# Gated attention's result with tokens on the partitions: squared and scaled there, then turned

**Profile.** The page is one execution under the profiler, slowest core; times in us unless marked ns, Lnnn a source line. Parts: engine busy times, 40 slices in busy tenths (PEclk is TensorE's granted clock), DMA queues, the critical chain, the costliest instruction groups (busy, mean ns, idle before and its releaser), DMA issues.

```text
span 1553.2 us, 17854 instructions
## 1 busy us (share of the span) xinstructions
PE 1484.7 (96%) x7266; PEld 1193.7 (77%) x7266; DVE 696.3 (45%) x1129; ACT 624.8 (40%) x1162; POOL 135.4 (9%) x74
## 2 busy tenths in 40 slices
PE   6999989999999999999999997999879999999998
PEld 5878767666677788888888886877668888888886
DVE  5444423546532654332323345487634434334343
ACT  7334322565532464321313235455764423223222
POOL 0101110110001201010100101000000001000100
PEclk9999999999999999999999998999989999999999
DMA  6331222011121614222323212232101323133221
GB/s 214 102 109 56 80 108 82 28 42 54 55 68 59 226 55 136 96 95 82 109 81 121 83 55 83 82 109 68 41 28 60 119 80 122 61 102 108 89 74 54
DMA packets 38275, 135.02 MB, mean 87 GB/s; under 512 B 4897, under 2 KB 5281, under 8 KB 37937
## 3 DMA queue, kind: packets, MB, share of 16 engines
q1 hardware_dynamic: 38192, 133.88, 26.3%
HBM read 131.76 MB, written 2.10 MB: 86 GB/s over the span
## 4 chain that ended last, share of the span: by engine, by line
PE 87%; DVE 5%; ACT 5%; issue 2%; DMA 1%; SPq 0%; POOL 0%; DVEq 0%; ACTq 0%
PE bank L1201 12%; PE bank L1203 12%; PE bank L1202 12%; PE bank L1253 9%; PE bank L1255 9%; PE bank L1254 9%; PE bank L1234 3%; PE bank L1236 3%; PE bank L1235 3%; PE bank L1437 1%; PE bank L1463 1%; PE bank L1220 1%; PE bank L1222 1%; PE bank L1221 1%; PE bank L1449 1%
## 5 line engine op out<-in xcount | busy, mean ns | idle before, releaser
L1201 PE MATMUL bank<-h_hi,w_hi 128*128 128x512 f32 x848 | 333.7, 394 | 0.8 <-DVE cat L2453 0.8
L1202 PE MATMUL bank<-h_hi,w_lo 128*128 128x512 f32 x848 | 330.9, 390 | 0.0
L1203 PE MATMUL bank<-h_lo,w_hi 128*128 128x512 f32 x848 | 330.7, 390 | 0.0
L1558 ACT ACTIVATE w_hi<-w_raw 128x1024 fp32r<-128x1024 f32 (+2 forms) x227 | 229.8, 1034 | 250.5 <-PE bank L1255 192.6
L2003 DVE TENSOR_TENSOR w_lo<-w_raw,w_hi 128x1024 fp32r<-128x1024 f32 (+1 forms) x182 | 228.5, 1267 | 185.2 <-ACT w_hi L1558 185.1
L2495 POOL TENSOR_TENSOR w_lo<-w_raw,w_hi 128x1024 fp32r<-128x1024 f32 (+2 forms) x45 | 108.3, 2406 | 1043.5 <-ACT w_hi L1558 1043.5
L1201 PEld LDWEIGHTS bank<-h_hi,w_hi 128*128 128x128 f32 x848 | 159.6, 188 | 36.9 <-issue 2.9
L1203 PEld LDWEIGHTS bank<-h_lo,w_hi 128*128 128x128 f32 x848 | 159.6, 188 | 33.5
L1202 PEld LDWEIGHTS bank<-h_hi,w_lo 128*128 128x128 f32 x848 | 159.6, 188 | 32.4 <-issue 0.2
L1253 PE MATMUL bank<-w_hi,f_hi 128*128 128x512 f32 x432 | 168.2, 389 | 0.0
L1255 PE MATMUL bank<-w_lo,f_hi 128*128 128x512 f32 x432 | 168.1, 389 | 0.0
(11 more groups left out here) (256 smaller groups left out, 2039.3 us busy)
## 6 DMA issues: line engine op xcount, KB each, us to landing
w_raw<-in_wstream SPq DMA_DIRECT2D x224, 512.0 KB, 3.3
x<-in_x SPq DMA_DIRECT2D x8, 512.0 KB, 7.6
w_k<-in_w_k SPq DMA_DIRECT2D x1, 2048.0 KB, 8.3
w_v<-in_w_v SPq DMA_DIRECT2D x1, 2048.0 KB, 8.8
w_raw<-in_wstream SPq DMA_DIRECT2D x8, 256.0 KB, 2.9
out<-acc SPq DMA_DIRECT2D x8, 256.0 KB, 2.1
w_raw<-in_wstream SPq DMA_DIRECT2D x2, 444.0 KB, 4.2
con<-in_constants SPq DMA_DIRECT2D x1, 712.0 KB, 10.0
```

The lines of the kernel that those rows point to most:

```text
L1201: self.nc.tensor.matmul(o, hi[:, j, cols], in_hi[:, j, :], start=(j == 0), stop=False)
L1202: self.nc.tensor.matmul(o, lo[:, j, cols], in_hi[:, j, :], start=False, stop=False)
L1203: done = self.nc.tensor.matmul(o, hi[:, j, cols], in_lo[:, j, :], start=False, stop=(j == nk - 1))
L1558: return self.nc.scalar.activation(out, in_, function, **how)
```

**Timings so far.**

| what | value |
|---|---|
| median of 3 runs | 1556.28 us (1555.81 to 1558.77) |
| profiled execution | 1555.0 us, its span 1553.2 us |
| TensorE matmul busy | 1484.7 us, 96% of the span |
| VectorE, ScalarE, GpSimd busy | 45%, 40%, 9% |
| chain that ended last | 87% on TensorE |
| mean of a state update on VectorE (128x256) | 480 ns |
| granted clock, 204 to 214, 214 to 226, 226 to 240 us | 0.93, 0.92, 1.00 of full speed |
| TensorE busy in those stretches | 6.85 of 10, 12.00 of 12, 11.60 of 14 us |

**Reference program.**

```python
attn = jnp.where(causal, jnp.einsum('bhncd,bhnsd->bhncs', qe, ke), 0.0)   # within a chunk
o = jnp.einsum('bhncs,bhnse->bhnce', attn, vh)
upd = jnp.einsum('bhncd,bhnce->nbhde', kd, vh)
_, s_prev = lax.scan(step, init, (decay, upd))         # state = decay * state + upd
o = o + jnp.einsum('bhncd,nbhde->bhnce', qe, s_prev)
o = o * lax.rsqrt(jnp.mean(o * o, axis=-1, keepdims=True) + RMS_EPS) * norm_g
...
return o * jax.nn.silu(r)
```

**Patch.** Each result bank now holds two tiles of 128 tokens x 256 value features instead of 128 features x 512 tokens. The scores are the stationary operand, the values and the states the moving one, 256 columns wide; a state product writes 64 of the partitions. ScalarE's square sums over the row as it goes. VectorE scales the rows into the buffer of the head's keys; TensorE turns eight 128 x 128 tiles of them, and VectorE takes those out of PSUM with the gain. A head has ten steps instead of nine: the first result now stands before the second group of state updates, a step for the turn comes last, and FILLS has other places.

```diff
-FILLS = [(1, 3, 6), (1, 4), (1, 4), (0, 2, 4)]
+FILLS = [(1, 4, 8), (1, 8), (1, 8), (1, 4, 8)]
...
+def gla_rows(k, h):
+
+    return k.qkd[:, h % 2, 1:3, :].rearrange("p a (b e) -> p (a b) e", e=DV)
...
-        for g in range(2):
-            self.gla_update(h, g)
-            yield
-            self.gla_state(h, g)
-            yield
-        for j in range(2):
-            self.gla_out(h, j)
-            yield
+        self.gla_update(h, 0)
+        yield
+        self.gla_state(h, 0)
+        yield
+        self.gla_update(h, 1)
+        yield
+        self.gla_out(h, 0)
+        yield
+        self.gla_state(h, 1)
+        yield
+        self.gla_out(h, 1)
+        yield
         self.gla_norm(h)
+        yield
+        self.gla_turn(h)
         yield
... TensorE
     def gla_out(self, h, j):
-        bank = self.take("core", ("o", h, j), ("o_normed", 2 * h + j + 1))
+        bank = self.take("core", ("o", h, j), ("o_scaled", 4 * h + 2 * j + 2))
         self.wait_ge("attn_made", h + 1)
-        e0 = DV * h + P * j
-        for p in range(TT):
-            self.nc.tensor.matmul(bank[:, P * p:P * p + P], k.v_gla[:, p, e0:e0 + P], k.junk[:, P * p:P * p + P],
-                                  start=(p == 0), stop=False, skip_group_check=True)
-        for n in range(1, NCH):
+        for p in (2 * j, 2 * j + 1):
+            self.nc.tensor.matmul(bank[:, DV * (p % 2):DV * (p % 2) + DV], k.junk[:, P * p:P * p + P],
+                                  k.v_gla[:, p, DV * h:DV * (h + 1)], start=(p % 2 == 0), stop=False,
+                                  skip_group_check=True)
+        for n in range(max(4 * j, 1), 4 * j + 4):
+            p, r = n // 2, CHUNK * (n % 2)
             self.wait_ge("state_made", 7 * h + n)
-            m = self.nc.tensor.matmul(bank[:, CHUNK * n:CHUNK * (n + 1)], k.states[:, n - 1, P * j:P * j + P],
-                                      k.qkd[:, h % 2, 0, CHUNK * n:CHUNK * (n + 1)], start=False,
-                                      stop=(n == NCH - 1), skip_group_check=True)
+            m = self.nc.tensor.matmul(bank[r:r + CHUNK, DV * (p % 2):DV * (p % 2) + DV],
+                                      k.qkd[:, h % 2, 0, CHUNK * n:CHUNK * (n + 1)], k.states[:, n - 1, :], start=False,
+                                      stop=(n % 4 > 1), skip_group_check=True)
         m.then_inc(k.sem["o_raw"], 1)

-    def gla_norm(self, h):
-        bank = self.take("core", ("o_sumsq", h), ("o_rs", 2 * h + 1))
-        self.wait_ge("o_squared", 2 * h + 2)
+    def gla_turn(self, h):
+        rows = gla_rows(k, h)
         for j in range(2):
-            m = self.nc.tensor.matmul(bank[:, :], k.C("ones"), k.qkd[:, h % 2, 1 + j, :], start=(j == 0), stop=(j == 1))
-        m.then_inc(k.sem["o_sumsq"], 1)
+            bank = self.take("core", ("o_t", h, j), ("o_normed", 2 * h + j + 1))
+            self.wait_ge("o_scaled", 4 * h + 4)
+            for p in range(TT):
+                m = self.nc.tensor.transpose(bank[:, P * p:P * p + P], rows[:, p, P * j:P * j + P], k.C("ident"))
+            m.then_inc(k.sem["o_turned"], 1)
... ScalarE
     def gla_out(self, h, j):
-        self.act(k.qkd[:, h % 2, 1 + j, :], self.bank("o", h, j)[:, :], ACT.Square).then_inc(k.sem["o_squared"], 1)
+        for p in (2 * j, 2 * j + 1):
+            self.act(gla_rows(k, h)[:, p, :], self.bank("o", h, j)[:, DV * (p % 2):DV * (p % 2) + DV], ACT.Square,
+                     accum_out=k.stat[:, 0, h % 2, p:p + 1]).then_inc(k.sem["o_squared"], 1)
     def gla_norm(self, h):
-        rs = k.qkd[:, h % 2, 0, :]
-        self.wait_ge("o_sumsq", h + 1)
-        self.act(rs, self.bank("o_sumsq", h)[:, :], ACT.Ln, bias=k.C("eps")[:, 0:1],
-                 scale=1.0 / DV).then_inc(k.sem["o_rs"], 1)
+        total, log, out = k.stat[:, 0, h % 2, :], k.stat[:, 0, 2, :], k.stat[:, 0, 3 + h % 2, :]
+        self.wait_ge("o_squared", TT * h + TT)
+        self.act(log, total, ACT.Ln, bias=k.C("eps")[:, 0:1], scale=1.0 / DV).then_inc(k.sem["o_rs"], 1)
         self.wait_ge("o_rs", 2 * h + 1)
-        self.act(rs, rs, ACT.Exp, scale=-0.5).then_inc(k.sem["o_rs"], 1)
+        self.act(out, log, ACT.Exp, scale=-0.5).then_inc(k.sem["o_rs"], 1)
... VectorE
     def gla_norm(self, h):
         self.wait_ge("o_rs", 2 * h + 2)
+        for p in range(TT):
+            self.nc.vector.tensor_scalar(gla_rows(k, h)[:, p, :],
+                                         self.bank("o", h, p // 2)[:, DV * (p % 2):DV * (p % 2) + DV],
+                                         k.stat[:, 0, 3 + h % 2, p:p + 1], None, ALU.mult).then_inc(k.sem["o_scaled"], 1)
+
+    def gla_turn(self, h):
         for j in range(2):
-            self.nc.vector.scalar_tensor_tensor(k.o_gla[:, 2 * h + j, :], self.bank("o", h, j)[:, :],
-                                                k.V("gla_norm_g", j), k.qkd[:, h % 2, 0, :], ALU.mult,
-                                                ALU.mult).then_inc(k.sem["o_normed"], 1)
+            self.wait_ge("o_turned", 2 * h + j + 1)
+            self.nc.vector.tensor_scalar(k.o_gla[:, 2 * h + j, :], self.bank("o_t", h, j)[:, :], k.V("gla_norm_g", j),
+                                         None, ALU.mult).then_inc(k.sem["o_normed"], 1)
```

More of the change, by code:

```diff
@@ L204 @@
 load_alpha zeroed alpha_done gate_dve gate_act attn_raw attn_made kd_turned kd_rows_made upd_done state_made o_raw
-o_squared o_sumsq o_rs o_normed r_sig og_made gate_exp gate_d load_w1k load_w1v load_pek load_pev load_w2k load_w2v
+o_squared o_rs o_scaled o_turned o_normed r_sig og_made gate_exp gate_d load_w1k load_w1v load_pek load_pev load_w2k load_w2v
 v4_zero pad_zero win_made fold_made part_raw part_made hid_raw hid_exp hid_made cmp_kv kc_made v4_made pc_zero cmp_raw cmp_dve cmp_exp pc_turned pc_t_made
@@ L909 @@
     gla_begin = gla_gate_in = gla_gate_sum = gla_gate_exp = gla_attn = gla_kd = gla_update = gla_state = nothing
-    gla_out = gla_norm = load_w1_k = compression_begin = cmp_windows = cmp_hidden = cmp_fold = cmp_silu = cmp_project = nothing
+    gla_out = gla_norm = gla_turn = load_w1_k = compression_begin = cmp_windows = cmp_hidden = cmp_fold = cmp_silu = cmp_project = nothing
     nsa_begin = cmp_score = cmp_softmax = cmp_turn = cmp_value = key_score = key_prob = key_weigh = nothing
@@ L2143, in gla_norm @@
         self.wait_ge("o_rs", 2 * h + 2)
+        for p in range(TT):
[3 more added lines that the diff above has]
+    def gla_turn(self, h):
+        k = self.k
         for j in range(2):
-            self.nc.vector.scalar_tensor_tensor(k.o_gla[:, 2 * h + j, :], self.bank("o", h, j)[:, :],
-                                                k.V("gla_norm_g", j), k.qkd[:, h % 2, 0, :], ALU.mult,
-                                                ALU.mult).then_inc(k.sem["o_normed"], 1)
+            self.wait_ge("o_turned", 2 * h + j + 1)
+            self.nc.vector.tensor_scalar(k.o_gla[:, 2 * h + j, :], self.bank("o_t", h, j)[:, :], k.V("gla_norm_g", j),
+                                         None, ALU.mult).then_inc(k.sem["o_normed"], 1)
     def nv_out(self, n, i, t):
```

**After the run.** Faster: a run takes 0.87% less time than it did.

The changed kernel took 1543.66 us (median of 4 runs, 1542.09 to 1544.70) against 1556.2 us (median of 4): a ratio of 0.9913, 95% interval 0.9895 to 0.9931. The profiled execution took 1543.56 us, its span 1541.8 us, 11.4 us less than the span before.

The account below looks back on a forecast made before the run. TensorE was taken to bound the kernel, busy almost all of the gated-attention stretch. Work saved 7.5 us plus waits removed 9 minus waits added 6 gave about 10 us less: 1546 us, range 1540 to 1553.

Parts of the forecast that it names:

- The term of TensorE's work: All four attention heads: summing products replaced by transposes and state products overlapping, about 7 to 8 us saved, 7.5 in the sum.
- the product with ones: Each head's summing product for the norm, 1.98 us, goes; with eight transposes coming instead, 0.8 us saved.
- The guess that the passes overlap: State products, 14 passes of 256 columns per head, overlap because outputs lie in alternating partition halves; about 1.1 us saved.
- The term of the waits added: Heads 1 and 2: second half of the states queues on VectorE behind evacuation and split; about 3 us each, 6 in all.
- VectorE's extra scaling: VectorE's added scaling of rows in the heads was to be hidden; no time was charged for it.
- The term of the waits removed: Waits of TensorE around the heads' norm, turned keys, states and scores go; together some 9 us.
- The wait for kd_rows: Last head: a tile between the turn of kd and the updates ends this 3.15 us wait and half-speed matmuls, another 2 us.
- the 0.7 us behind the squares: Three heads: the summing product's 0.7 us wait goes, as a linear tile separates the last product from what needs the norm.
- the wait for the states: TensorE's existing wait for states: about 1 us of it was to go.
- the wait of 1.4 us before the scores: Wait ahead of the scores: 1 us of it was to go.
- The strongest way to the other side: Heads: no overlap of state products, both new waits drop the clock, all gain given back, 1560 us; slower overall given 0.04.

**Why the prediction was right.**

The prediction was 1546 us, range 1540 to 1553, faster with 0.87; measured were 1543.7 us, 12.5 us less (ratio 0.9913, interval 0.9895 to 0.9931). It was a sum over the stretch of the attention heads: 7.5 us of TensorE's work saved, 9 us of its waits removed, 6 us of waits added, so about 10 us less.

**The main cause.** Most of the gain is the last attention head: its new tile order joined to the new layout. From that head's scores to the second compression product (the first work of the sparse attention) the traces show 48.1 us before and 39.5 us after, 8.6 of the 11.4 us between the two spans. TensorE idled 5.5 us there before (3.15 us for kd_rows, the turned keys that ScalarE copies out of PSUM, 1.6 us for the states, 0.7 us for the squares) and 0.2 us after; its busy time fell from 42.6 to 39.3 us, the cheaper products and the end of the matmuls at half clock (granted clock 0.96 before, 1.00 after). The two parts need each other: with only the last head's three fill tiles moved, in the old layout, this stretch took 45.4 us, with the new layout in the old order 47.5 us.

**Neither part does it alone.** The layout with the old order took 1563.4 us (ratio 1.0040), slower than before; the new order in the old layout 1547.8 us (0.9911); both, with the states ahead of the first result, 1538.2 us (0.9881). The layout makes TensorE's work less and the way from the last result to the turn longer, through squares, logarithm, exponential and four scalings. With the old order no tile of other work stands in between in three heads, and in head 0 its evacuation and a split come ahead of the scalings; the turn waits 13.7 us in the four heads.

**The term of TensorE's work, 7.5 us: right in kind, somewhat too large.** With the same tile order and full clock, heads 1 and 2 cost 33.3 and 33.2 us of TensorE in the old layout and 31.6 us in the new: 1.6 to 1.7 us a head, not 1.9. The transposes were priced at 1.2 us for eight and took 0.87; the product with ones was priced at 1.98 us and took 1.72 where nothing held it up. Eight state passes take 1.01 us where the states are ready. In the last head they take 2.03 us, as TensorE follows the states that VectorE makes 0.5 us apart, so the state products save nothing there: all 14 of that head take 3.0 us, as they did before. For four heads that comes to about 6 us, an estimate. The guess that the passes overlap was tested by writing them all to one half of the partitions: eight took 1.87 us. The Trainium skill, page "TensorEngine Tiling (Array Packing)", section "Overview", gives up to 2 times as the theoretical speedup where a dimension is at most 64, as the 64 weight columns are here. 1.87 to 1.01 us is 1.85 times, so the trace agrees.

**The term of the waits added, 6 us: right.** In heads 1 and 2 the second group of states comes behind the evacuation (1.19 us) and the split (1.22 us) of a tile, while TensorE stands before the second result for 1.4 to 1.5 us and then takes the states at their pace. With the states put ahead of the first result, these heads took 32.2 and 31.6 us instead of 34.9 and 34.6, 5.7 us less together, and the kernel 1538.2 us instead of 1543.7. So in these two heads the change loses more than its layout brings there (68.2 us before, 69.5 after). That VectorE's extra scaling is hidden was right: no wait for the turn is left.

**The term of the waits removed, 9 us: about the right size, one item wrong.** The wait for kd_rows, its half clock, the 0.7 us behind the squares in three heads and the wait for the states went as forecast, the last with 1.6 us and not 1. But the wait of 1.4 us before the scores is that of head 0, ahead of everything that the change touches, and it stands unchanged in every trace. And a wait of 0.6 us for kd_rows came in head 1, which was not forecast.

**How much of the hit is luck.** The forecast 10 us were to come in the heads. Between the first scores and the second compression product the two traces show 155.4 us before and 149.4 after, 6.0 us less. That pair is unfair to the change, since head 0 ran at a granted clock of 1.00 before and 0.92 after; against a second trace of the kernel before, with 0.92 there too, it is 158.6 to 149.4, 9.2 us less. So the sum held for the heads at like clock. The rest of the measured gain, 5.1 us between the two traces, came from a part for which the forecast had nothing. That the two together ended inside the range is in part luck.

**What was not forecast: the part behind the heads.** From the second compression product to the end, with the same instructions, the span left is 1303.9 us before and 1298.8 us after. These 5.1 us lie almost whole in some 100 us, from 460.7 to 562.0 us before and from 454.4 to 551.1 us after, cut here at the same VectorE instructions in both. Before:

```profile
460.70:511.70 51.00, 48.42 (x206) 39.29 (x205) 18.56 (x18) 17.19 (x23) 6.89 (x4) 0.97 0.27 86
...
535.30:562.00 26.70, 23.91 (x108) 19.58 (x107) 10.75 (x26) 14.30 (x42) 2.46 (x1) 0.94 0.34 123
```

After:

```profile
454.40:503.50 49.10, 46.52 (x204) 37.94 (x203) 18.85 (x18) 17.31 (x23) 6.73 (x4) 1.00 0.27 88
...
527.20:551.10 23.90, 22.72 (x108) 18.50 (x107) 10.71 (x25) 14.24 (x43) 2.48 (x1) 1.00 0.36 132
```

The first stretch is 1.9 us shorter at a granted clock of 1.00 instead of 0.97, the second 2.8 us at 1.00 instead of 0.94. The second holds the place where TensorE turns the first rows of the feed-forward input, first before, then after:

```profile
546.30 1.24 PE L1284 MATMUL bank<-con,acc 128*128 128x128 f32 x8 [2.79 <-ACT acc L1558]
...
547.76 0.63 PE L1254 MATMUL bank<-w_hi,h_lo 128*128 128x512 f32 x1
```

```profile
536.19 1.06 PE L1296 MATMUL bank<-con,acc 128*128 128x128 f32 x8 [0.88 <-ACT acc L1575]
...
537.01 0.48 PE L1265 MATMUL bank<-w_hi,h_hi 128*128 128x512 f32 x1
```

Before, 2.79 us of idle time end in matmuls at half clock (0.63 us each); after, 0.88 us end at full clock. Why the same program waits differently there, and why its clock drops in one kernel and not in the other, stays open. The kernel before repeats its number (1303.5 us in its second trace). But equal numbers need not have one cause: the new layout in the old order shows 1304.7 us, and it is slower than the kernel before from that product to the middle of this stretch (285.1 against 282.0 us, with a granted clock of 0.92 from 300 to 363 us) and faster behind it (673.7 against 676.0). The five kernels with other fill places show 1298.8 to 1301.7 us. Whether the new tile order brings the 5.1 us or scatter of the clock's drops does, no run here separates.

**The strongest way to the other side.** It was that the state products don't overlap and that the two new waits drop the clock. Neither came: the granted clock is 1.00 in heads 1 and 2 with waits of 1.4 to 1.5 us. It was not without ground: with the layout alone, whose waits are 3 to 4 us in each head, the clock there was 0.90 and 0.88.

**What to carry to other kernels.**

A layout that makes the bottleneck engine's work cheaper can make a chain on the other engines longer. Price both: here the same new layout cost 6 us with the old tile order (ratio 1.0040 to the kernel before) and saved about 5 us with the new one (ratios 0.9911 without it and 0.9881 with it, with intervals that overlap; the traces show 1.6 to 1.7 us less work a head). What differs is whether independent tiles stand between the last product and the step that needs its norm. And when a step is moved later in a program-ordered engine, look at what it now queues behind: the states, moved one step later, stood behind an evacuation and a split, and it cost 5.7 us in two heads. Last, compare stretches only where the granted clock is the same: one head at 0.92 instead of 1.00 hid 3 us of this change.

**What the runs showed of the hardware.**

- Half-width products (64 weight columns, float32, two passes each, 256 columns moving) into one PSUM bank overlapped when neighbours wrote different halves of the partitions and not when all wrote the same: eight passes 1.01 us alternating, 1.87 us into one half; six passes 1.01 and 1.44 us.
- The clock's drops are not the same from run to run of one kernel. Head 0 of the kernel before took 39.1 us at a granted clock of 1.00 in one trace and 42.3 us at 0.92 in the other, with the same 1.4 us wait before it. So 3.2 us of a stretch can't be read as an effect of a change without a second trace. The fastest and slowest of 17 runs of that kernel are 8 us apart.
- A wait of 1.6 us for the states was followed by matmuls at half clock in two kernels (14 passes 2.88 and 2.89 us instead of 1.52) and not in the kernel before (1.52 us).
